# A streaming encoder block whose output projection and second up projection run in narrower column passes

## The diff under test

`unit` gets a parameter `width`. It walks over the 512 columns in passes of that width, and in each pass over all 8 slices of k with their three products. In the output projection even units use 256 columns and odd units 128; the 16 up units of the second half use 256. All other units keep 512. The counter `unit_done` still goes up once, after the last pass.

```diff
-            def unit(g, u, n, bank, rhs, start=True, stop=True, first=None, order=range(KT)):
+            def unit(g, u, n, bank, rhs, start=True, stop=True, first=None, order=range(KT), width=TOK):
...
-                o = ps[:, bank, :]
-                for k in order:
-                    if first:
-                        first(k)
-                    mm(o, w_h[:, b, k], r_h(k), start and k == order[0], False)
-                    mm(o, w_h[:, b, k], r_l(k), False, False)
-                    last = mm(o, w_l[:, b, k], r_h(k), False, stop and k == order[-1])
+                for c in range(0, TOK, width):
+                    o = ps[:, bank, c:c + width]
+                    for k in order:
+                        if first and c == 0:
+                            first(k)
+                        mm(o, w_h[:, b, k], r_h(k)[:, c:c + width], start and k == order[0], False)
+                        mm(o, w_h[:, b, k], r_l(k)[:, c:c + width], False, False)
+                        last = mm(o, w_l[:, b, k], r_h(k)[:, c:c + width], False, stop and k == order[-1])
                 last.then_inc(unit_done.sem, 1)
...
                     unit(g, U_OUT, m, m % 2, hid, first=mix_ready if m == 0 else None,
-                         order=(4, 5, 6, 7, 0, 1, 2, 3))
+                         order=(4, 5, 6, 7, 0, 1, 2, 3), width=P if m % 2 else 2 * P)
...
-                    unit(g, i * 4 + (U_MLP + 32 * half), s, s % 2, hid)
+                    unit(g, i * 4 + (U_MLP + 32 * half), s, s % 2, hid, width=2 * P if half else TOK)
```

## What the kernel has to compute

```python
def reference(x, norm1_w, w_in, ..., w_out, norm2_w, w1, w2):
    h = _rmsnorm(x, norm1_w[l])
    proj = h @ w_in[l]
    ...
    mix = jnp.concatenate([o_gdn, o_attn.astype(x.dtype)], axis=-1)
    x = x + mix @ w_out[l]                                   # output projection, 1024 x 1024

    h2 = _rmsnorm(x, norm2_w[l])
    x = x + jnp.square(jax.nn.relu(h2 @ w1[l])) @ w2[l]      # up 1024 x 4096, down 4096 x 1024
    return x
```

## The kernel as it stood

| | |
|---|---|
| time, median of 2 runs | 2802.75 us (2801.5 to 2804.0) |
| profiled execution, span | 2799.2 us |
| TensorE products (PE) busy | 2707.4 us, 97% of the span |
| TensorE weight loads (PEld) busy | 2227.9 us, 80% |
| VectorE (DVE) busy | 1467.9 us, 52% |
| ScalarE (ACT) busy | 1007.6 us, 36% |
| chain that ended last | PE 72%, issue 24%, POOL 2%, DVE 1%, ACT 1% |

### One profiled run, no edit

The page is one execution under the profiler, slowest core; times in us unless marked ns, Lnnn a source line. Parts: engine busy times, 40 slices in busy tenths (PEclk is TensorE's granted clock), DMA queues, the critical chain, the costliest instruction groups (busy, mean ns, idle before and its releaser), DMA issues.

```text
span 2799.2 us, 38877 instructions
## 1 busy us (share of the span) xinstructions
PE 2707.4 (97%) x13726; PEld 2227.9 (80%) x13726; DVE 1467.9 (52%) x2205; ACT 1007.6 (36%) x1813; POOL 127.5 (5%) x157
## 2 busy tenths in 40 slices
PE   6999999999999999999999999999999999999998
PEld 4878878888878877888787887888888788788886
DVE  6565464364656636435465654634546555563444
ACT  4445332122444533222344453322234544421222
POOL 0011000000001100000000110000000011000000
PEclk9989999999998999999999899999999989999999
DMA  4210122224320012223332001222333200222232
GB/s 183 90 46 1 39 90 98 91 97 146 133 90 31 1 54 90 98 90 122 120 135 83 24 1 61 98 98 90 131 118 127 76 16 1 75 98 96 92 135 75
DMA packets 62028, 233.74 MB, mean 84 GB/s; under 512 B 7233, under 2 KB 7233, under 8 KB 61121
## 3 DMA queue, kind: packets, MB, share of 16 engines
q1 hardware_dynamic: 55728, 203.09, 21.7%
q0 software_dynamic: 6160, 28.84, 2.8%
HBM read 223.52 MB, written 8.39 MB: 83 GB/s over the span
## 4 chain that ended last, share of the span: by engine, by line
PE 72%; issue 24%; POOL 2%; DVE 1%; ACT 1%; POOLq 0%; DVEq 0%; ACTq 0%
PE ps L1074 70%; POOL pp L317 1%; PE ps L1277 1%; PE ps L1191 1%; POOL xi L327 0%; POOL qkvz L334 0%; ACT xi L561 0%; PE ps L1257 0%; DVE h_l L1013 0%; DVE acc L661 0%; DVE eg L982 0%; PE ps L1245 0%; DVE eg L985 0%; ACT dt L578 0%; DVE h_l L991 0%
## 5 line engine op out<-in xcount | busy, mean ns | idle before, releaser
L1074 PE MATMUL ps<-h_h,w_h 128*128 128x512 f32 x2016 | 797.2, 395 | 22.8 <-DVE h_l L1013 9.1
L1074 PE MATMUL ps<-h_h,w_l 128*128 128x512 f32 x2016 | 786.7, 390 | 0.0
L1074 PE MATMUL ps<-h_l,w_h 128*128 128x512 f32 x2016 | 786.5, 390 | 0.0
L653 DVE TENSOR_TENSOR w_l<-stage,w_h 128x1024 fp32r<-128x1024 f32 x385 | 473.5, 1230 | 347.4 <-ACT w_h L363 334.3
L363 ACT CAST w_h<-stage 128x1024 fp32r<-128x1024 f32 x385 | 401.9, 1044 | 571.4 <-PE ps L1074 562.9
L1074 PEld LDWEIGHTS ps<-h_h,w_h 128*128 128x128 f32 x2016 | 378.9, 188 | 122.3 <-DVE h_l L1013 12.5
L1074 PEld LDWEIGHTS ps<-h_l,w_h 128*128 128x128 f32 x2016 | 379.1, 188 | 80.0 <-issue 3.8
L1074 PEld LDWEIGHTS ps<-h_h,w_l 128*128 128x128 f32 x2016 | 378.9, 188 | 79.5
L1074 PE MATMUL ps<-ff_h,w_l 128*128 128x512 f32 x1024 | 407.1, 398 | 0.0
L1074 PE MATMUL ps<-ff_l,w_h 128*128 128x512 f32 x1024 | 405.3, 396 | 0.0
L1074 PE MATMUL ps<-ff_h,w_h 128*128 128x512 f32 x1024 | 403.9, 394 | 0.0
(11 more groups left out here) (153 smaller groups left out, 2422.3 us busy)
## 6 DMA issues: line engine op xcount, KB each, us to landing
stage<-w SPq DMA_DIRECT2D x385, 512.0 KB, 3.3
x_next<-x POOLq DMA_DIRECT2D x20, 512.0 KB, 6.4
xs<-x POOLq DMA_DIRECT2D x4, 2048.0 KB, 8.8
out<-xs POOLq DMA_DIRECT2D x32, 256.0 KB, 2.3
bia<-bias POOLq DMA_DIRECT2D x1, 1536.0 KB, 7.4
cst<-con SPq DMA_DIRECT2D x1, 1152.0 KB, 5.4
prm<-par SPq DMA_DIRECT2D x1, 38.5 KB, 1.8
```

What stands on the lines that cost most here:

```text
L653: dve.tensor_tensor(w_l[:, b], stage[:, s], w_h[:, b].bitcast(F32), ALU.subtract).then_inc(w_lo.sem, 1)
L1074: return pe.matmul(o, a, b, start=start, stop=stop)
```

## Timing with the edit

Slower: a run takes 4.4% more time than it did.

The changed kernel took 2925.21 us (median of 2 runs, 2924.65 to 2925.77) against 2802.75 us before: 1.044 times as long, with a 95% interval of 1.042 to 1.046. It is slower by 122.5 us.

What follows compares the result with a forecast made beforehand. The prediction took TensorE to bound the kernel where the change acts. Passes of 256 lose 33 us and passes of 128 lose 89 us, together 122 us, giving 2,925 us, range 2,895 to 3,110.

Steps and rivals of the forecast that it cites:

- The stage is bound by TensorE: Second up projection and output projection: TensorE busy 115 us throughout and 76.25 of 80 us, so changes reach the end almost fully.
- A pass has a floor of about 0.11 us that its columns do not move: Narrowed units: weight load sets a pass's floor, 0.108 to 0.110 us each in f32 products and transposes of differing widths.
- A pass of 256 at 0.122 us, one of 128 at 0.115.: Up and output projections: 1,920 products in passes of 256 lose 33 us; 384 output products in passes of 128 lose 89.
- The rival, that passes of 128 lose the fast path: Odd output units: four passes cost 0.888 us, loss there 254 us, time 3,090 us; four chances in ten.
- The way to no loss, that passes scale with their columns: Narrowed units: loads overlap further, passes take 0.1135 and 0.057 us, time stays 2,803 us; within 2% had chance 0.04.

## Looking back

### Why the prediction was right, and what its sum left out

The main cause of the loss is that each narrow pass loads its 128 weight columns again, and at full clock such a load takes about 0.11 us whatever the width of the pass. A product of 512 columns hides one load behind its 0.227 us. A pass of 128 is too short for that: four of them take 4 x 0.112 = 0.447 us, and 384 such products lose 84.5 us of the 122.5. With only the odd output units narrowed, the kernel took 2896.55 us against 2802.39, and its output projection grew from 47.6 to 68.9 us in each group, 85 us in four. With the weight columns of those units cut to 64 (half of their outputs left out) and the moving columns kept, the pass fell from 0.112 to 0.060 us and the output projection became 80 us shorter.

- **The stage is bound by TensorE**, so a change there goes into the end. Right. TensorE was busy for 85.00 of 85.00 us in the second up projection after the change, and with the second up projection alone narrowed the kernel took 2821.7 us, 19 us more, where 1,536 products at 0.013 us make 20.
- **A pass has a floor of about 0.11 us that its columns do not move**, read from f32 products of 64 columns and transposes of 128 that both took 0.11 us. Right. Passes of 128 took 0.112 us, passes of 64, tried on the odd units, 0.112 as well. That the floor is the weight load was an argument then; the run with half of the weight columns, at 0.060 us a pass, shows it. The Trainium skill, "TensorE: Matmul & The Clock Gate", section "LDWEIGHTS (loading the stationary operand)", gives a load as its columns over 1.2 in ns, an estimate of 107 ns for 128 columns and 53 ns for 64. The trace agrees within 7 ns at full clock, with passes of 112 and 60 ns; but passes of 64 moving columns took 0.213 us at 1.2 GHz, and the page's formula has no clock in it. There the measurement decides.
- **A pass of 256 at 0.122 us, one of 128 at 0.115.** Both a little too dear: measured 0.120 and 0.112. By the steady distances 1,920 products of two passes lose 25 us, not 33, and 384 of four passes 84.5 us, not 89: 109 us, not 122. Half of a 512-column product would be 0.1135 us; why a pass of 256 takes 0.006 us more is not shown, as no run takes this part of the loss, 25 us, to pieces.
- **What the sum left out** is of about the same size as the 13 us by which it priced the passes too dear, and so the time came out at 2,925.21 us against a forecast of 2,925; the closeness is partly luck. In the first output unit four slices are ready and four must wait for the mixed heads. With the columns walked in an outer loop only half of the ready work lies ahead of that wait, so the wait grew from 1.47 to 2.79 us in each group, 5.3 us in all. Behind it TensorE's clock fell to 0.50 for about 3 us, some 1.5 us in each group. It fell once more at the first up unit, which took 7.6 us instead of 6.6 in each group. With the first unit back at 512 columns the wait was 1.47 us, the clock behind it 1.00, and the output projection 3.1 us shorter in each group; with only the slices ahead of the wait at 512, wait and clock were the same and the output projection 2.9 us shorter. The fall at the first up unit stayed in both.
- **The rival, that passes of 128 lose the fast path** and run as two instructions of 0.111 us each like plain f32 products, for 3,090 us and with four chances in ten. It did not happen: each stays one instruction, 3 x 512 of them, and takes 0.112 us.
- **The way to no loss, that passes scale with their columns** to 0.057 us at 128. It did not happen with 128 weight columns. With 64, a pass of 128 took 0.060 us; so the streaming of 128 columns could have been that short, had the load not held it.

One part stays open. Two repairs at the first unit each saved about 12 us in the output projection by its own rows, yet the whole time fell only by 5 to 6 us, which is no more than the runs of one such kernel differ by (2914.33 to 2921.43 us, and 2918.23 to 2926.75). In both profiles the delta rule, which no edit touches, took 7 us longer than in the changed kernel, 6 of them in one group, where the clock was 0.89 instead of 0.94. In the second repair the first input projection took another 1.5 us more, at a clock of 0.99. Whether the kernel or chance sets these spells is not shown: with the second up projection alone narrowed, one run took 2828.44 us and the other three 2820.56 to 2822.58.

### What to carry to other kernels

Before a matmul is split along its moving columns, set the length of the shorter pass beside the distance at which weight loads can follow each other (in the traces here 0.11 us for 128 weight columns at full clock); a pass below it costs that much however few columns it has, and each product pays it as often as it has passes. If narrow passes are wanted, look also at what is ready ahead of a wait: a column loop outside the contraction loop postpones work that could have filled it. A gain of a few microseconds in one stage should be checked by that stage's own rows, since spells of low clock elsewhere, 6 us in one group here, can hide it in the total.

### What the runs showed of the hardware that was not expected

- Passes of 64 columns, with TensorE busy without a gap, ran at 1.00 of the clock for some microseconds, after which the clock fell to 0.50 and each pass went from 0.112 to 0.213 us; passes of 128, equally without a gap, held 1.00. A busy engine alone did not keep the clock up here.
- The wait of 2.04 us at the first up unit left the clock at 1.00 behind an output unit in passes of 512 columns, but it fell behind one in passes of 128 (clock 0.66 over the 5 us from the first up product, in all four groups of the changed kernel).
- The same wait was not always followed by the same clock. With 64 weight columns in the odd output units, one wait of 2.79 us at the first output unit and one of 2.04 us at the first up unit, both in the first group, left the clock at 1.00; in the other three groups it was 0.66 over the 5 us behind either wait.
- At half of the weight columns a pass of 128 moving columns takes 0.060 us, below the 0.074 us that f32 products with 64 weight columns show in the same kernel.
